# Handing three groups of gate rows to all partitions: TensorE selector matmuls in place of a round trip through device memory

**Profile.** One profiled execution on the slowest core, in us unless ns is written; L12 is line 12 of the kernel. 1 busy time (PEld: TensorE's weight loads), 2 busy tenths in 40 slices (PEclk: granted clock), 3 DMA queues, 4 the chain that ended last, 5 costly groups with the idle time before them and its releaser, 6 DMA issues.

```text
span 2813.0 us, 39706 instructions
## 1 busy us (share of the span) xinstructions
PE 2765.3 (98%) x14589; PEld 2362.9 (84%) x14589; DVE 1788.0 (64%) x2101; ACT 1381.5 (49%) x1761; POOL 49.0 (2%) x81
## 2 busy tenths in 40 slices
PE   7999999999999999999999999999999999999999
PEld 6888888888888888888877888878888888888887
DVE  5676766665655656556566666775667467657655
ACT  5555554455544434444456555554544344434453
POOL 1000000000000000000000100000000000000000
PEclk9999999999999999999999999999999999999999
DMA  7555556565556555565646555545565555555653
GB/s 232 169 181 174 165 164 197 190 191 190 180 195 193 191 190 187 194 189 194 204 164 203 183 166 175 158 142 194 171 197 187 194 192 180 195 194 179 229 187 137
DMA packets 413962, 519.89 MB, mean 185 GB/s; under 512 B 8938, under 2 KB 320528, under 8 KB 413488
## 3 DMA queue, kind: packets, MB, share of 16 engines
q1 hardware_dynamic: 410448, 508.39, 55.0%
q0 software_dynamic: 3424, 10.28, 1.2%
HBM read 514.43 MB, written 4.21 MB: 184 GB/s over the span
## 4 chain that ended last, share of the span: by engine, by line
PE 92%; DVE 3%; ACT 3%; issue 1%; DMA 0%; SPq 0%; ACTq 0%; DVEq 0%
PE ps L1796 37%; PE ps L1798 19%; PE ps L1806 11%; PE ps L1808 11%; PE ps L1807 11%; DVE E L1617 1%; ACT split L552 1%; DVE split L1086 1%; PE pw L1895 1%; ACT junk L583 1%; PE pw L1838 1%; DMA raw<-in_w_in 0%; ACT X L594 0%; PE pw L1896 0%; PE pw L1890 0%
## 5 line engine op out<-in xcount | busy, mean ns | idle before, releaser
L1086 DVE TENSOR_TENSOR split<-raw,split 128x1024 fp32r<-128x1024 f32 x960 | 1155.1, 1223 | 697.1 <-ACT split L552 692.3
L552 ACT ACTIVATE split<-raw 128x1024 fp32r<-128x1024 f32 x960 | 1003.0, 1056 | 821.8 <-PE ps L1808 452.2
L1796 PE MATMUL ps<-X,split 128*128 128x512 f32 x4352 | 1376.0, 397 | 2.8 <-DVE X L1118 1.4
L1798 PEld LDWEIGHTS ps<-X,split 128*128 128x128 f32 x4352 | 818.6, 188 | 193.5
L1798 PE MATMUL ps<-X,split 128*128 128x256 f32 x4352 | 856.0, 278 | 0.0
L1796 PEld LDWEIGHTS ps<-X,split 128*128 128x128 f32 x4352 | 665.9, 189 | 5.6 <-DVE X L1118 1.9
L1806 PE MATMUL ps<-split,X 128*128 128x512 f32 x1408 | 550.4, 391 | 2.8 <-ACT E L761 1.2
L1808 PE MATMUL ps<-split,X 128*128 128x512 f32 x1408 | 548.4, 389 | 0.0
L1807 PE MATMUL ps<-split,X 128*128 128x512 f32 x1408 | 548.3, 389 | 0.0
L1806 PEld LDWEIGHTS ps<-split,X 128*128 128x128 f32 x1408 | 264.7, 188 | 58.1 <-ACT E L761 2.3
L1808 PEld LDWEIGHTS ps<-split,X 128*128 128x128 f32 x1408 | 264.5, 188 | 55.3
(11 more groups left out here) (233 smaller groups left out, 1094.8 us busy)
## 6 DMA issues: line engine op xcount, KB each, us to landing
raw<-in_w_up SPq DMA_DIRECT2D x152, 1024.0 KB, 5.5
raw<-in_w_in SPq DMA_DIRECT2D x136, 1024.0 KB, 5.1
raw<-in_w_down SPq DMA_DIRECT2D x108, 1024.0 KB, 5.1
raw<-in_w_out SPq DMA_DIRECT2D x32, 1024.0 KB, 5.1
raw<-in_w_ple_gate SPq DMA_DIRECT2D x32, 1024.0 KB, 5.1
raw<-in_w_br_moba SPq DMA_DIRECT2D x8, 1024.0 KB, 5.4
raw<-in_w_br_diff SPq DMA_DIRECT2D x8, 1024.0 KB, 5.4
raw<-in_w_ple_proj SPq DMA_DIRECT2D x4, 1024.0 KB, 5.0
```

The source lines that it names most:

```text
L552: A(split[:, k % RING, :, 0, :], raw[:, (k // 2) % RING, HALF * (k % 2):HALF * (k % 2) + HALF, :], ACT.Copy).then_inc(hi_done, 1)
L1086: TT(split[:, k % RING, :, 1, :], raw[:, (k // 2) % RING, HALF * (k % 2):HALF * (k % 2) + HALF, :], split[:, k % RING, :, 0, :], ALU.subtr ...
L1796: MM(ps[:, 2 * s + j, :], stay[:, 0, j * P:j * P + P], move, start=start, stop=False, skip_group_check=True)
L1798: ins = MM(ps[:, 2 * s + j, 0:TOK], stay[:, 1, j * P:j * P + P], move[:, 0, :], start=False, stop=stop, skip_group_check=True)
```

**Timings so far.**

| what | before |
|---|---|
| time, median of 3 runs | 2814.26 us (2813.36 to 2814.78) |
| time of the profiled execution | 2814.78 us |
| its span in the profile | 2813.0 us |
| busy: TensorE, VectorE, ScalarE | 2765.3, 1788.0, 1381.5 us |
| granted TensorE clock, mean | 0.997 of full speed |
| device memory read, written | 514.43 MB, 4.21 MB |

**Computes.**

```python
# second block: 4 mLSTM heads (ig, lf) and 8 forgetting-attention heads (logf)
ig = (mi + mlstm_gate_bias[i, :MLSTM_HEADS]).astype(f32).transpose(0, 2, 1)
lf = jax.nn.log_sigmoid((mf + mlstm_gate_bias[i, MLSTM_HEADS:]).astype(f32)).transpose(0, 2, 1)
ha = mlstm_chunkwise(heads_a(mq), heads_a(mk), heads_a(mv), ig, lf)
...
logf = jax.nn.log_sigmoid((ff + fox_f_bias[i]).astype(f32))
hb = forgetting_attention(qb, kb, vb, logf).astype(x.dtype)
...
# in mlstm_chunkwise
D = jnp.where(causal, bi[..., :, None] - bi[..., None, :] + ii[..., None, :], -jnp.inf)
m_comb = jnp.maximum(inter, jnp.max(D, axis=-1))
w_intra = jnp.exp(D - m_comb[..., None])
...
h = num / jnp.maximum(jnp.abs(den), jnp.exp(-m_comb))[..., None]
...
# in forgetting_attention
F = jnp.cumsum(logf, axis=1).transpose(0, 2, 1)
s = s + Fqi[..., None] - F[:, :, None, :]
```

**Patch.** The round trip goes: three writes, three broadcast reads, six semaphores and the waits on them. In its place VectorE writes a selector `SEL` once, a 16 x 2048 copy of the 16 x 16 identity with each column repeated 128 times, into partitions 0 to 15 of the upper half of G. Before half 11 TensorE makes 8 float32 matmuls (4 x 128 selector against 4 x 256 rows) that put the maximum and floor rows on all partitions of the four banks of `pw`, and before half 12 it makes 8 more (16 x 128 against 16 x 256) for the decay rows. ScalarE copies the banks to G in three activations, after its halves 10 and 11, the last with the sign turned; GpSimd's subtraction of the decay rows becomes an addition. GpSimd's `wt` now waits for the last of 30 gate steps, where it had waited for the maximum rows alone. TensorE waits before half 13 for step 30 in place of step 25.

```diff
--- before.py
+++ after.py
@@ -242,10 +242,9 @@
     eps_col, neg_lambda, gq_scaled, g_sub_scaled = small[:, 60:61], small[:, 24:25], small[:, 57:58], small[:, 58:60]
 
     GR = E[:, 8:16, :]
-    pads = [GR[0:4, 5:8, :].rearrange("p a b -> p (a b)")[:, 384 * k:384 * k + 384] for k in range(2)]
-    gate_rows = nc.dram_tensor("gate_rows", (16, TOK), F32).ap()
-
-    GATE_STEPS = 25
+    SEL = G[:, 8:16, :].rearrange("p a b -> p (a b)").rearrange("p (r c) -> p r c", r=16)
+
+    GATE_STEPS = 30
 
     def vec(name, k):
         c = col[name]
@@ -275,9 +274,6 @@
     o_raw, o_squares, o_sums, o_root, o_normed, o_hi, o_ready = (sem(n) for n in ("o_raw", "o_squares", "o_sums", "o_root", "o_normed", "o_hi", "o_ready"))
     sig_done, gated, ple_gated, out_ready = (sem(n) for n in ("sig_done", "gated", "ple_gated", "out_ready"))
     conv_done, hid_done, hid_hi, hid_ready = (sem(n) for n in ("conv_done", "hid_done", "hid_hi", "hid_ready"))
-    max_rows_left, floor_rows_left, decay_rows_left = (sem(n) for n in ("max_rows_left", "floor_rows_left", "decay_rows_left"))
-    max_rows_landed, floor_rows_landed, decay_rows_landed = (
-        sem(n) for n in ("max_rows_landed", "floor_rows_landed", "decay_rows_landed"))
     gates, gate_split_hi, gate_split_lo = sem("gates"), sem("gate_split_hi"), sem("gate_split_lo")
     wt_arg, wt_done, pt_gated, den_done, den_abs, bias_done = (sem(n) for n in ("wt_arg", "wt_done", "pt_gated", "den_done", "den_abs", "bias_done"))
     qk_squares, qk_sums, qk_root, qk_ready = (sem(n) for n in ("qk_squares", "qk_sums", "qk_root", "qk_ready"))
@@ -489,22 +485,9 @@
             pool.dma_start(ple_kept[:, u * WIDE:u * WIDE + WIDE].rearrange("(q p) c -> p q c", p=P), E_tok[:, :, u * WIDE:u * WIDE + WIDE]).then_inc(ple_left, 16)
 
 
-        pool.wait_ge(gates, 12)
-        pool.dma_start(gate_rows[8:16, :], GR[4:12, 4]).then_inc(decay_rows_left, 16)
-        pool.wait_ge(gates, 21)
-        pool.dma_start(gate_rows[0:4, :], pads[0][:, P:384]).then_inc(max_rows_left, 16)
-        pool.wait_ge(gates, 23)
-        pool.dma_start(gate_rows[4:8, :], GR[0:4, 3]).then_inc(floor_rows_left, 16)
-        pool.wait_ge(max_rows_left, 16)
-        pool.dma_start(G_MAX, gate_rows[0:4, :].partition_broadcast(P)).then_inc(max_rows_landed, 16)
-        pool.wait_ge(floor_rows_left, 16)
-        pool.dma_start(G_FLOOR, gate_rows[4:8, :].partition_broadcast(P)).then_inc(floor_rows_landed, 16)
-        pool.wait_ge(decay_rows_left, 16)
-        pool.dma_start(G_DECAY, gate_rows[8:16, :].partition_broadcast(P)).then_inc(decay_rows_landed, 16)
-
         def wt(i):
 
-            pool.wait_ge(max_rows_landed, 16)
+            pool.wait_ge(gates, GATE_STEPS)
             if not isinstance(i, int):
                 pool.wait_ge(pt_gated, i)
             row = G_MAX[:, bass.ds(i, 1), :].rearrange("p a t -> p (a t)")
@@ -517,16 +500,14 @@
 
         pool.wait_ge(o_ready, 16)
 
-        pool.wait_ge(decay_rows_landed, 16)
-
         def decay(q):
 
             pool.wait_ge(logits_done, 16 + 2 * q)
             for hh in range(2):
                 rows = G_DECAY[:, bass.ds(2 * q + hh, 1), :].rearrange("p a t -> p (a t)")
                 first = G_DECAY[:, bass.ds(2 * q + hh, 1), 0:P].rearrange("p a t -> p (a t)")
-                steps.step(nc.gpsimd.tensor_tensor(DK[:, hh, 0:P], mask[:, 0:P], first, ALU.subtract))
-                nc.gpsimd.tensor_tensor(DK[:, hh, P:384], mask[:, P:384], rows, ALU.subtract).then_inc(bias_done, 1)
+                steps.step(nc.gpsimd.tensor_tensor(DK[:, hh, 0:P], mask[:, 0:P], first, ALU.add))
+                nc.gpsimd.tensor_tensor(DK[:, hh, P:384], mask[:, P:384], rows, ALU.add).then_inc(bias_done, 1)
         loop(pool, steps, 4, 2, decay)
 
 
@@ -914,6 +895,11 @@
             if m == 9:
                 gate_step(23, GR[0:4, 3], GR[0:4, 2], ACT.Exp, scale=-1.0)
                 gate_step(25, small[:, 48:56], pw[:, 0, 0:8], ACT.Copy)
+            if m == 10:
+                gate_step(27, G_MAX.rearrange("p (a b) t -> p a (b t)", a=2), pw[:, 0:2, :], ACT.Copy)
+                gate_step(28, G_FLOOR.rearrange("p (a b) t -> p a (b t)", a=2), pw[:, 2:4, :], ACT.Copy)
+            if m == 11:
+                gate_step(30, G_DECAY.rearrange("p (a b) t -> p a (b t)", a=4), pw[:, :, :], ACT.Copy, scale=-1.0)
 
         def mlstm(i):
             s = At("mlstm", i, 8, 4)
@@ -926,8 +912,6 @@
                 elif m == 2:
                     finish_mlstm(i - 1)
                 if m == (12 if first else 5):
-                    if first:
-                        act.wait_ge(gates, GATE_STEPS)
                     act.wait_ge(wt_arg, i + 1)
                     A(PR[:, 0, 0:TOK], PR[:, 0, 0:TOK], ACT.Exp, bias=small[:, bass.ds(48 + i, 1)])
                     A(PR[:, 0, TOK:384], PR[:, 0, TOK:384], ACT.Exp, bias=small[:, bass.ds(52 + i, 1)]).then_inc(wt_done, 1)
@@ -1532,6 +1516,8 @@
                 norm_sum(6)
                 norm_inverse(6)
                 norm_diagonal(6)
+            if m == 4:
+                steps.step(nc.vector.tensor_copy(SEL[0:16], ident[0:16, 0:16].unsqueeze(2).to_broadcast([16, 16, P])))
             if m == 5:
                 dve.wait_ge(gates, 2)
                 TT(GR[0:16, 1], pw[0:16, 0, 0:TOK], GR[0:16, 0], ALU.add).then_inc(gates, 1)
@@ -1556,6 +1542,7 @@
                     nc.vector.tensor_tensor(dst[:, P:384], src[:, P:384], src[:, P - back:384 - back], ALU.max).then_inc(gates, 1)
                     dve.wait_ge(gates, 14 + k)
                 TT(GR[0:4, 2], GR[0:4, 4], pads[0][:, P:384], ALU.add).then_inc(gates, 1)
+        pads = [GR[0:4, 5:8, :].rearrange("p a b -> p (a b)")[:, 384 * k:384 * k + 384] for k in range(2)]
 
         def mlstm(i):
             s = At("mlstm", i, 8, 4)
@@ -1584,8 +1571,6 @@
                     evac_values(s, 2, 6)
                 if m == (14 if first else 13):
 
-                    if first:
-                        dve.wait_ge(floor_rows_landed, 16)
                     dve.wait_ge(den_abs, i + 1)
                     steps.step(TT(rn[:, 1, :].unsqueeze(1), rn[:, 0, :].unsqueeze(1), G_FLOOR[:, bass.ds(i, 1), :], ALU.max))
                     settled()
@@ -2070,8 +2055,20 @@
                 for q in range(2):
                     ins = T(pw[:, 0, 4 * q:4 * q + 4], GR[0:4, 0, q * P:q * P + P], ident[0:4, 0:4])
                 ins.then_inc(gates, 1)
+            if m == 11:
+                pe.wait_ge(gates, 25)
+                top = GR[0:4, 5:8, :].rearrange("p a b -> p (a b)")[:, P:384]
+                for r in range(4):
+                    MM(pw[:, r // 2, (r % 2) * TOK:(r % 2) * TOK + TOK], SEL[0:4, r, :], top, start=True, stop=True)
+                    ins = MM(pw[:, 2 + r // 2, (r % 2) * TOK:(r % 2) * TOK + TOK], SEL[0:4, r, :], GR[0:4, 3], start=True, stop=True)
+                ins.then_inc(gates, 1)
+            if m == 12:
+                pe.wait_ge(gates, 28)
+                for r in range(8):
+                    ins = MM(pw[:, r // 2, (r % 2) * TOK:(r % 2) * TOK + TOK], SEL[0:16, 4 + r, :], GR[0:16, 4], start=True, stop=True)
+                ins.then_inc(gates, 1)
             if m == 13:
-                pe.wait_ge(gates, GATE_STEPS)
+                pe.wait_ge(gates, 30)
 
         def mlstm(i):
             s = At("mlstm", i, 8, 4)
```

**After the run.** New time over old: 1.0052, so slower.

| what | before | after |
|---|---|---|
| time, median of 5 runs | 2813.36 us (2812.96 to 2814.78) | 2828.77 us (2827.11 to 2831.46) |
| time of the profiled execution, its span | 2814.78, 2813.0 us | 2826.97, 2825.2 us |
| granted TensorE clock, mean | 0.997 | 0.995 |

The ratio is 1.0052, 95% interval 1.0041 to 1.0063. By these medians the kernel became 15.4 us slower, by the fastest runs 14.0 us (2826.97 - 2812.94, the latter from the larger set of runs used for the experiments), which is 7 us more than the added matmuls cost.

What follows compares the result with a forecast made beforehand. TensorE was taken to bound the kernel, busy 2765.3 of 2813.0 us. 2814.3 plus 7.0 (matmuls), 0.2 (hand-overs) and 0.3 (chance of stalls) gave 2821.8 us, range 2819.0 to 2826.0.

Steps and rivals of the forecast that it cites:

- the sum: Whole kernel: 2814.3 us plus 7.0 for matmuls, 0.2 for hand-overs and 0.3 for the chance of stalls gives 2821.8 us.
- The price of the matmuls: TensorE before halves 11 and 12: sixteen float32 matmuls of 256 columns at 0.44 us each cost 7.0 us.
- the hand-overs: TensorE's two hand-overs at the added matmul groups: may add 0.2 us, an estimate.
- The removed round trip gives back next to nothing: GpSimd and transfers: the round trip lies off TensorE's path, so removing it frees them but gains next to nothing.
- The copies, late splits and GpSimd's later arguments hide: Halves 10 to 15: ScalarE's copies (1.1, 1.1, 2 us) and GpSimd's arguments about 7 us later should not delay TensorE.
- The 0.3 us put in for stalls: Splits stay only about 1 us ahead of TensorE; a stall of 1 to 3 us is possible, entered as 0.3 us.
- The way to the other side: Added matmuls overlap at half price, 3.5 us, less broadcast writing returns 1 us: 2816.8 us, no change; within 0.2% 0.20.
- The 1 us that the missing broadcast writing was thought to give back at best: TensorE's weight loads: 2 MB less of broadcast writing relieves them by 1 us, in the case for no change.

**Why the prediction was wrong.**

**The main cause.** The kernel became 15.4 us slower where 7.5 us were forecast. About 7 us of that are the sixteen matmuls. The rest is TensorE's clock: matmuls that feed only 4 or 16 of the 128 contraction rows let it fall to half for about 10 us, 5.2 us lost by the granted clock in the trace, and a third fall 240 us later costs 1.7 us. With all 128 rows fed (the rows added weighted by zero), the same sixteen matmuls, and everything else of the change in place, the clock stayed at 1.00 around them and the kernel took 2821.52 us against 2814.45, 7.1 us more; the third fall, whose cause stays open (below), was absent there too. The step that failed is therefore the sum: it priced the added matmuls at their own durations and left all other work at its pace before, so that the lost clock (5.2 us, and 1.7 us later) stood in it at nothing. The 7.0, 5.2 and 1.7 us make up the 14.0 us between the fastest runs; the medians' last 1.4 us fits one more of the early falls near 36 and 712 us, which come and go from trace to trace.

**The price of the matmuls: right.** 7.0 us plus 0.2 for the hand-overs were forecast from 0.44 us for a float32 matmul of 256 columns. The trace shows one each 0.43 us, and the stretch around them (halves 10 to 14 of the stage `mlstm`) became 6.9 us longer in the run with 128 rows, where the clock stayed up. The Trainium skill says in "TensorE: Matmul & The Clock Gate", section "Why this matters for your kernels", that a single matmul with 32 contraction rows takes the same time as one with 128. The trace agrees for 4 rows: 0.43 us with 4 rows and 0.43 us with 128.

**The removed round trip gives back next to nothing: right as far as it shows.** TensorE's waits between 1500 and 1660 us are the same before and after (1.4, 1.2, 0.7 us). With only three of the sixteen matmuls left that stretch was still 2.1 us longer than before: 1.3 us of matmuls, and 0.8 us by which matmuls start later around the two groups.

**The copies, late splits and GpSimd's later arguments hide: right.** Copies of 2.08 and 1.88 us were measured where 2.2 and 2 were estimated, and ScalarE got GpSimd's first argument 7.8 us later than before (1580.38 against 1572.56 us) where 7 were. ScalarE idled for 6.09 us and TensorE was busy in every slice from 1562 to 1582 us. It was so too with 128 rows in every matmul (1566 to 1582 us), where no lost clock gave the other engines more time. The 0.3 us put in for stalls was not needed.

**The way to the other side: wrong in its direction.** Few contraction rows were thought, at best, to make the matmuls overlap and cost half. They cost the same, and the rows that were left unused cost more (5.2 us) than the overlap could have given (3.5 us). The 1 us that the missing broadcast writing was thought to give back at best did not show either: with three matmuls left the stretch grew by more than their price.

**The clock.** In the trace of the kernel after TensorE is recorded busy without a gap from 1562 to 1582 us, and the granted clock still goes from 1.00 to 0.50 about 3 us after the first 4-row matmul, stays there through the whole 128-row half behind it, and falls again behind the 16-row group. With 128 rows in the first group and 16 in the second only the second fall remained (1.7 us lost). So each group has its own fall, and the type (float32), sixteen matmuls and a selector that is nearly all zeros are not enough for one, as all three stayed in the run without a fall. The number of few-row matmuls matters too: a group of two of them (4 rows) was followed by no fall, a group of four by one. What it is about the rows no run separates: with 128 rows more of the weights and more of the moving data go into the matmul as well. The Trainium skill, "TensorE: Matmul & The Clock Gate", section "What's actually happening", says that the clock gate goes by how busy the engine has recently been, and that it has two states, 1.2 and 2.4 GHz. The trace agrees on the two states; on the first, busy time as the profile records it was 100% both with 4 and 16 rows, where the clock fell, and with 128, where it stayed, and here the measurement decides.

**What stays open.** The fall in the forgetting-attention stage comes behind TensorE's idle time of 2.00 us, which the kernel before also has without a fall. Each kernel was traced once. The fall was there in the traces in which the stretch around the added matmuls was 2.1, 8.9, 9.1 and 12.3 us longer, and absent at 0, 4.9 and 6.9 us. It came although every added matmul fed 128 rows (9.1 us, with five such matmuls more), so matmuls with few rows are not needed for it. With six few-row matmuls (4.9 us) it was absent there, but a fall of the same size stood behind the next idle time of this kind, at 1895 us. The fastest runs agree with the traces: the lengthening plus 1.7 us for one late fall gives the distance from the kernel before within 0.2 us in all five kernels that have one, and without it 6.9 against 7.2 us in the one that has none. That the moment at which the idle time comes decides it, moved by a few microseconds, fits all of this but was not shown: no run moved the idle time and nothing else.

**What to carry to other kernels.**

Where TensorE is busy for 98% of the span, a few microseconds of helper matmuls are paid in full, and taking over an off-path round trip wins nothing back. If a few rows must be spread over all partitions with a selector matmul, write the selector over all 128 partitions with zeros below and feed the whole buffer (finite values): the matmuls took the same 0.43 us, and the stretch around them was 5.4 us shorter than with 4 and 16 rows. After any change to TensorE's stream look at the granted clock in narrow windows behind it, since the mean over the program (0.997 against 0.995) nearly hides it.

**What the runs showed of the hardware that was not expected.**

- Eight matmuls of 4 contraction rows in a row (3.4 us of TensorE's time) brought a fall of the granted clock from 1.00 to 0.50 about 3 us after the first of them, and four of them (1.7 us) were followed by one 1.3 us after the last, with TensorE busy throughout. Two of them (0.9 us) were not.
- Eight matmuls of 16 rows did it as well, behind a full-clock half of 128-row matmuls. How many rows between 16 and 128 suffice was not tried.
- Idle times of TensorE of 2.0 to 2.7 us were followed by a fall of the clock worth about 1.7 us in some traces and by none in others. Near 36 us, where all kernels have the same code, it came in the five traces with 2.19 to 2.72 us of idle time and not in the two with 1.63 and 2.02 us. Near 712 us the idle time was 2.33 to 2.35 us in all seven traces and a fall came in three. In the forgetting-attention stage it was 2.00 to 2.02 us in all, and a fall came near 1810 to 1820 us in four traces and near 1895 us in one. The early falls fit the steps of about 1.4 us between runs of one kernel.
